# A hybrid attention block on eight cores: norm gains applied in the split of the weights instead of to the tokens

### What is the reference?

```python
def rmsnorm(x, g):
    y = x * lax.rsqrt(jnp.mean(x * x, axis=-1, keepdims=True) + EPS)
    return y * g

def reference(x, mem, g_mix, w_in, ...):          # x (1, 1024, 1024), mem (1, 256, 1024), f32
    h = rmsnorm(x, g_mix)
    proj = h @ w_in                               # (1024, 5896): columns of all branches and gates
    qa, ka, va, qf, kf, vf, fl, qm, gl = jnp.split(proj, SPLIT_POINTS, axis=-1)
    ya = swa_attention(rmsnorm(qa), rmsnorm(ka), va, ...) @ w_o_swa      # window of 128
    yf = forgetting_attention(rmsnorm(qf), rmsnorm(kf), vf, ...) @ w_o_fox   # all earlier tokens
    mk, mv = jnp.split(rmsnorm(mem, g_mem) @ w_mem_kv, 2, axis=-1)
    ym = memory_attention(rmsnorm(qm), rmsnorm(mk), mv) @ w_o_mem
    gates = sigmoid(gl + b_gate)                  # three gates of 1024
    x = x + (gates[0] * ya + gates[1] * yf + gates[2] * ym) @ w_out
    u = square(relu(rmsnorm(x, g_mlp) @ w_mlp_up))
    return x + u @ w_mlp_down
```

### What does the change do?

The gains `g_mix` and `g_mem` are no longer multiplied into the tokens and the memory. They are given as the scale of ScalarE's copy and as the scalar of VectorE's subtraction when a weight piece is split. A piece with several 128-row blocks beside one another needs one instruction for each, so a `swakv` piece is split in four parts and a `memk` or `memv` piece in two; a `kv` or `gate` piece has one. The query weights are not split, so `x_whole`, now without a gain, gets it in a second GpSimd instruction. The transposes of the forgetting attention's queries come behind piece `qm` 1 in place of `qm` 0.

```diff
-    ("qm", 0): [("raw", J_QA), SPLIT, ("turn", "job", J_QF)],
-    ("qm", 1): [SPLIT],
+    ("qm", 0): [("raw", J_QA), SPLIT],
+    ("qm", 1): [("turn", "job", J_QF), SPLIT],
...
-    ("gate", 1, 4): [SPLIT, ("prev_gain",)],
+    ("gate", 1, 4): [SPLIT],
...
-    ("gate", 2, 2): [SPLIT, ("x_prev",), ("mem_gain", 0)],
-    ("gate", 2, 3): [("gather", 7), ("out", 7), ("dup", J_QM), SPLIT, ("mem_gain", 1)],
+    ("gate", 2, 2): [SPLIT, ("x_prev",)],
+    ("gate", 2, 3): [("gather", 7), ("out", 7), ("dup", J_QM), SPLIT],
...
-        WHOLE_STEPS = 1
+        WHOLE_STEPS = 2
...
+        def scaled_parts(n, first=0):
+
+            kind, *a = PIECES[n]
+            at, parts = {"kv": (G_MIX + a[0], 1), "gate": (G_MIX + a[-1], 1), "swakv": (G_MIX + 4 * a[0], 4), "memk": (G_MEM + 2 * a[0], 2),
+                         "memv": (G_MEM + 2 * a[0], 2), "up": (G_MLP + a[-1], 1)}.get(kind, (None, 1))
+            wide = width(n) // parts
+            return [(slice(i * wide if i else first, (i + 1) * wide), None if at is None else vecs[:, at + i:at + i + 1]) for i in range(parts)]
...
                         gp.tensor_tensor(x_whole, xt_own.hi.bitcast(F32), xt_own.lo.bitcast(F32), ALU.add).then_inc(x_whole_done, 1)
+                        pool.wait_ge(x_whole_done, 1)
+                        gp.tensor_tensor(x_whole, x_whole, gain(G_MIX, KD, P), ALU.mult).then_inc(x_whole_done, 1)
...
-                    elif what == "x" and tuple(a) in POOL_GAINS:
-                        j, half = a
-                        ks = X_PART[half]
-                        pool.wait_ge(xt_first[j][half], 16)
-                        gp.tensor_tensor(xt(j).landed[:, ks], xt(j).landed[:, ks], gain(G_MIX + ks.start, 2, P), ALU.mult
-                                         ).then_inc(x_gained_pool, 1)
-                    elif what == "prev_gain":
-                        pool.wait_ge(prev_landed, 16)
-                        gp.tensor_tensor(xt_prev.landed, xt_prev.landed, gain(G_MIX, KD, P), ALU.mult).then_inc(c_gained, 1)
-                    elif what == "mem_gain":
-                        half, = a
-                        ks = slice(4 * half, 4 * half + 4)
-                        pool.wait_ge(mem_landed, 16)
-                        gp.tensor_tensor(mem_t.landed[:, ks], mem_t.landed[:, ks], gain(G_MEM + 4 * half, 4, M), ALU.mult).then_inc(c_gained, 1)
...
-                act.wait_ge(vecs_landed, 16)
                 for what, *a in TIMELINE:
                     if what == "x":
                         ks, count = x_part(*a)
-                        if tuple(a) in POOL_GAINS:
-                            act.wait_ge(x_gained_pool, POOL_GAINS.index(tuple(a)) + 1)
+                        if a[0] < 2:
+                            act.wait_ge(xt_first[a[0]][a[1]], 16)
                         else:
-                            act.wait_ge(x_gained, max(count - len(POOL_GAINS), 1))
+                            act.wait_ge(xt_landed[(a[0] - 1) % 2], 16 * (a[0] // 2))
...
                         if n == 0:
                             hi, _, landed = w(0, W_FIRST)
+                            act.wait_ge(vecs_landed, 16)
                             act.wait_ge(w_first_landed, 16)
-                            copy(hi, landed).then_inc(w_first_hi, 1)
-                        hi, _, landed = w(n, slice(0 if n else W_FIRST.stop, width(n)))
+                            copy(hi, landed, scale=vecs[:, G_MIX:G_MIX + 1]).then_inc(w_first_hi, 1)
                         act.wait_ge(w_landed[LANDED_AT[n]], 16 * fills(n))
                         if n in HIGH_AFTER:
                             act.wait_ge(w_used, HIGH_AFTER[n] + 1)
-                        if PIECES[n][0] == "up":
-                            copy(hi, landed, scale=up_gain(n)).then_inc(w_hi_done, 1)
-                        else:
-                            copy(hi, landed).then_inc(w_hi_done, 1)
+                        for cut, scale in scaled_parts(n, 0 if n else W_FIRST.stop):
+                            hi, _, landed = w(n, cut)
+                            last = copy(hi, landed, **({} if scale is None else {"scale": scale}))
+                        last.then_inc(w_hi_done, 1)
...
-                        act.wait_ge(c_gained, half + 2)
+                        act.wait_ge(mem_landed, 16)
                         copy(mem_t.hi[:, 4 * half:4 * half + 4], mem_t.landed[:, 4 * half:4 * half + 4]).then_inc(c_hi, 1)
...
-                        act.wait_ge(c_gained, 1)
+                        act.wait_ge(prev_landed, 16)
                         copy(xt_prev.hi, xt_prev.landed).then_inc(c_hi, 1)
...
-                        if j < 2:
-                            dve.wait_ge(xt_first[j][a[1]], 16)
-                        else:
-                            dve.wait_ge(xt_landed[(j - 1) % 2], 16 * (j // 2))
-                        if tuple(a) not in POOL_GAINS:
-                            tt(part_of[2], part_of[2], gain(G_MIX, ks.stop, P), ALU.mult).then_inc(x_gained, 1)
...
-                        hi, lo, landed = w(n, slice(0 if n else W_FIRST.stop, width(n)))
                         dve.wait_ge(w_hi_done, splits(n))
-                        lo_of(lo, landed, up_gain(n) if PIECES[n][0] == "up" else None, hi).then_inc(w_lo_done, 1)
+                        for cut, scale in scaled_parts(n, 0 if n else W_FIRST.stop):
+                            hi, lo, landed = w(n, cut)
+                            last = lo_of(lo, landed, scale, hi)
+                        last.then_inc(w_lo_done, 1)
```

More of the change, by code:

```diff
@@ L496, in block_program @@
         x_whole_done = sem("x_whole_done")
-        x_gained, x_gained_pool, x_hi, x_lo, x_squared, x_stat = (sem(f"x_{k}") for k in ("gained", "gained_pool", "hi", "lo", "squared", "stat"))
+        x_hi, x_lo, x_squared, x_stat = (sem(f"x_{k}") for k in ("hi", "lo", "squared", "stat"))
         w_landed = [sem(f"w_landed{i}") for i in range(PLACES + len(ROOMS))]
@@ L512, in block_program @@
         prev_landed, mem_landed, bias_landed, bias_ready = sem("prev_landed"), sem("mem_landed"), sem("bias_landed"), sem("bias_ready")
-        c_gained, c_hi, c_lo = sem("c_gained"), sem("c_hi"), sem("c_lo")
+        c_hi, c_lo = sem("c_hi"), sem("c_lo")
         swav_hi, swav_lo, memv_hi, memv_lo = sem("swav_hi"), sem("swav_lo"), sem("memv_hi"), sem("memv_lo")
@@ L520, in gain @@
             return vecs[:, at:at + count].unsqueeze(2).to_broadcast([P, count, tokens])
-        def up_gain(n):
-            at = G_MLP + PIECES[n][2]
-            return vecs[:, at:at + 1]
+        def scaled_parts(n, first=0):
[4 more added lines that the diff above has]
+            return [(slice(i * wide if i else first, (i + 1) * wide), None if at is None else vecs[:, at + i:at + i + 1]) for i in range(parts)]
         index = {piece: n for n, piece in enumerate(PIECES)}
@@ L545, in xt @@
             return xt_own if j == 0 else xt_slot[(j - 1) % 2]
-        POOL_GAINS = [(j, part) for part in range(4) for j in range(2)][1:]
         X_PART = [slice(k, k + 2) for k in range(0, KD, 2)]
@@ L1403, in _ @@
                             dve.wait_ge(w_first_hi, 1)
-                            tt(lo, landed, hi.bitcast(F32), ALU.subtract).then_inc(w_first_lo, 1)
-                        hi, lo, landed = w(n, slice(0 if n else W_FIRST.stop, width(n)))
+                            lo_of(lo, landed, vecs[:, G_MIX:G_MIX + 1], hi).then_inc(w_first_lo, 1)
                         dve.wait_ge(w_hi_done, splits(n))
-                        lo_of(lo, landed, up_gain(n) if PIECES[n][0] == "up" else None, hi).then_inc(w_lo_done, 1)
+                        for cut, scale in scaled_parts(n, 0 if n else W_FIRST.stop):
+                            hi, lo, landed = w(n, cut)
+                            last = lo_of(lo, landed, scale, hi)
+                        last.then_inc(w_lo_done, 1)
                     elif what == "kvout":
```

### What did one profiled run look like?

The page is one execution under the profiler, slowest core; times in us unless marked ns, Lnnn a source line. Parts: engine busy times, 40 slices in busy tenths (PEclk is TensorE's granted clock), DMA queues, the critical chain, the costliest instruction groups (busy, mean ns, idle before and its releaser), DMA issues.

```text
span 375.8 us, 5265 instructions; the slowest of 8 cores (372.7 to 375.8 us)
## 1 busy us (share of the span) xinstructions
PE 356.5 (95%) x1896; PEld 301.4 (80%) x1896; DVE 296.9 (79%) x386; ACT 245.3 (65%) x359; POOL 72.6 (19%) x85
## 2 busy tenths in 40 slices
PE   5899999999999999999988999899999999999995
PEld 5798989999985468888868788787777888888873
DVE  1666564565567998799889986998989999997892
ACT  2557464364537468597669885863859989776780
POOL 2414243685342400003052202000001000000000
PEclk9899999999999999999999999999999999999999
DMA  7991341566899999897898995599999999999921
GB/s 122 289 312 72 116 154 43 182 212 167 250 274 274 296 282 260 230 325 205 236 338 290 205 293 149 159 295 334 266 323 328 291 326 308 311 324 327 341 98 57
DMA packets 32998, 90.78 MB, mean 242 GB/s; under 512 B 3587, under 2 KB 6828, under 8 KB 32716
## 3 DMA queue, kind: packets, MB, share of 16 engines
q1 hardware_dynamic: 30428, 85.20, 74.8%
q10 hardware_dynamic: 2544, 5.24, 5.3%
HBM read 87.80 MB, written 2.11 MB: 239 GB/s over the span
## 4 chain that ended last, share of the span: by engine, by line
PE 46%; DVE 21%; DMA 12%; POOL 6%; issue 5%; ACT 5%; SPq 3%; ACTq 0%; POOLq 0%; DVEq 0%
PE psum L648 12%; PE psum L649 12%; PE psum L650 12%; DVE w_lo L1360 6%; DMA w_landed<-in_w_mlp_down 5%; DMA xt_slot_landed<-in_x_feat 5%; PE psum L882 4%; PE psum L744 3%; POOL head_rstd L1065 2%; DVE dup L1454 2%; DMA row_slot<-in_x_rows 2%; ACT w_hi L1144 1%; POOL decay L1094 1%; POOL head_rstd L1063 1%; PE psum L713 1%
## 5 line engine op out<-in xcount | busy, mean ns | idle before, releaser
L1360 DVE TENSOR_TENSOR w_lo<-w_landed,w_hi 128x1024 fp32r<-128x1024 f32 (+2 forms) x94 | 114.7, 1247 | 11.4 <-ACT w_hi L1144 11.0
L1144 ACT ACTIVATE w_hi<-w_landed 128x1024 fp32r<-128x1024 f32 (+2 forms) x95 | 96.4, 1050 | 17.4 <-DMA w_landed<-in_w_in 9.1
L648 PE MATMUL psum<-w_hi,xt_slot_hi 128*128 128x384 f32 x168 | 55.2, 328 | 1.3 <-DVE xt_slot_lo L1398 0.9
L650 PE MATMUL psum<-w_hi,xt_slot_lo 128*128 128x384 f32 x168 | 54.2, 323 | 0.0
L649 PE MATMUL psum<-w_lo,xt_slot_hi 128*128 128x384 f32 x168 | 54.2, 323 | 0.0
L1361 DVE SCALAR_TENSOR_TENSOR w_lo<-w_landed,vecs,w_hi 128x1024 fp32r<-128x1024 f32 x32 | 39.4, 1279 | 3.6 <-ACT w_hi L1144 3.5
L1144 ACT ACTIVATE w_hi<-w_landed,vecs 128x1024 fp32r<-128x1024 f32 x32 | 34.9, 1146 | 4.7 <-DMA w_landed<-in_w_mlp_up 2.8
L1063 POOL TENSOR_SCALAR head_rstd<-head_ssq 128x8 f32<-128x8 f32 (+1 forms) x13 | 10.1, 779 | 127.9 <-DVE head_ssq L1441 127.8
L648 PE MATMUL psum<-w_hi,xt_own_hi 128*128 128x512 f32 (+3 forms) x80 | 30.5, 381 | 4.2 <-DVE w_lo L1404 2.1
L648 PEld LDWEIGHTS psum<-w_hi,xt_slot_hi 128*128 128x128 f32 x168 | 32.0, 190 | 2.1 <-DVE xt_slot_lo L1398 1.1
L649 PEld LDWEIGHTS psum<-w_lo,xt_slot_hi 128*128 128x128 f32 x168 | 32.0, 191 | 0.0
(11 more groups left out here) (251 smaller groups left out, 761.2 us busy)
## 6 DMA issues: line engine op xcount, KB each, us to landing
w_landed<-in_w_in SPq DMA_DIRECT2D x38, 512.0 KB, 7.0
w_landed<-in_w_mlp_up SPq DMA_DIRECT2D x32, 512.0 KB, 20.4
w_landed<-in_w_mlp_down SPq DMA_DIRECT2D x32, 512.0 KB, 20.2
w_landed<-in_w_mem_kv SPq DMA_DIRECT2D x8, 512.0 KB, 11.5
w_landed<-in_w_out SPq DMA_DIRECT2D x8, 512.0 KB, 12.4
w_landed<-in_w_in SPq DMA_DIRECT2D x7, 516.0 KB, 12.1
row_slot<-in_x_rows SPq DMA_DIRECT2D x7, 512.0 KB, 7.4
xt_slot_landed<-in_x_feat SPq DMA_DIRECT2D x6, 512.0 KB, 5.3
```

The costliest lines, as they stand in the source:

```text
L648: mm(out, a_hi, b_hi, start=first, stop=False)
L650: return mm(out, a_lo, b_hi, start=False, stop=last)
L1144: copy = lambda out, src, **scale: nc.scalar.activation(out, src, ACT.Copy, **scale)
L1360: return tt(out, psum_part, hi.bitcast(F32), ALU.subtract)
```

### How long did it take before?

| | |
|---|---|
| time, median of 3 runs (lowest) | 377.27 us (376.45) |
| profiled execution: time; span of its slowest core | 377.56; 375.8 us |
| TensorE busy | 356.5 us (95%) |
| VectorE; ScalarE; GpSimd busy | 296.9; 245.3; 72.6 us |
| VectorE, ScalarE, GpSimd busy from 190 to 210 us | 19.0; 16.3; 7.4 of 20 us |
| TensorE busy from 0 to 10, 10 to 20, 20 to 40 us | 5.6; 8.4; 19.6 us |
| TensorE, granted clock from 10 to 20 us; else | 0.83; 0.99 or 1.00 |
| first matmul with `x_whole` starts | 110.2 us |
| low half by VectorE, 128x256; 128x1024 | 0.41 to 0.42; 1.2 us |
| high half by ScalarE, 128x256; 128x1024 | 0.40; 1.05 us |

### What did the forecast say?

TensorE, busy 356.5 of 375.8 us, was taken as the bound, so only its gaps could fill. Terms 0.5 + 0.8 + 0.4 + 1.6 + 0.5 - 0.6 = 3.2 us off 377.3 us gave 374.0 us, range 371.4 to 376.4 us.

### Faster or slower?

Run time went down by 0.73%.

| | before | after |
|---|---|---|
| time, median of 6 runs each (lowest) | 376.96 us (375.88) | 374.25 us (373.14) |
| ratio after to before, 95% interval | | 0.9927 (0.9908 to 0.9947) |
| spans of the eight cores, profiled execution | 372.7 to 375.8 us | 367.3 to 373.3 us |
| median span of cores 0 to 3; of cores 4 to 7 | 374.1; 374.5 us | 368.8; 369.8 us |

The change takes 2.7 us off the time, 0.7%, where 3.2 us was forecast. The time is that of the slowest core. In the profiled executions the mean span of the eight cores fell by 4.5 us and that of the slowest by 2.5 us, so the cores lie further apart than before.

A forecast was written before the change was run, and what follows sets the result against it.

The forecast's parts named there:

- Start and key stage: Token gains gone from VectorE: 0.5 us less wait for the first weight low half, 0.8 us at the xt_slot_lo wait.
- the start itself: Program start: without the 0.43 us token gain, TensorE's 2.1 us wait for the first weight low half shrinks about 0.5 us.
- Moved query transposes: Forgetting queries' transposes: moving them saves perhaps 0.4 us of the 0.6 us of shorter waits for VectorE's dup.
- The memory's scaling: At 195 us: without GpSimd's scaling beside VectorE, TensorE's wait for dup falls from 2.2 to 0.6 us, 1.6 us back.
- the gate sums: Behind the dup wait at 195 us: perhaps 0.5 us more saved once GpSimd no longer scales the memory.
- Parts of the splits: swakv in four, memory pieces in two: near 2.4 us more VectorE work between 190 and 215 us, 0.5 us seen.
- The second GpSimd pass over the unsplit tokens: x_whole, between 107.8 and 110.2 us: an added pass of 2.0 to 2.4 us just fits, costing 0.1 us.

### Why was the prediction right in its total and wrong in its terms?

The forecast was 374.0 us, between 371.4 and 376.4 us; 374.25 us was measured. The sum was made of gains at the start and in the key stage, at the moved query transposes and at the memory's scaling, less the price of splitting pieces in parts: 3.2 us, which taken off 377.3 us is 374.1 and not 374.0 us. The total fits by luck: 1.1 of the 2.7 us come from the end of the program, which was not in the sum, and terms that missed cancel.

**Main cause of the outcome.** The largest gain on a core is ahead of the memory's matmuls, where the median core needs 64.6 us in place of 67.3 us, because GpSimd no longer multiplies the memory's gain beside VectorE at 195 us. Taking this away alone shortened the stretch ahead of the memory's matmuls from 67.3 to 64.1 us, and putting it back in the changed kernel lengthened it from 64.6 to 67.9 us: 3.2 us each way. GpSimd multiplications that nobody waited for, in the same place of the changed kernel, stretched VectorE's 128x512 multiply from 0.69 to 1.42 us and made the stretch 2.7 us longer, so it is contention between the two engines and not a dependency. Before the change that multiply took 2.38 us and TensorE waited 2.2 us for it. The Trainium skill, page "SBUF — State Buffer", section "SBUF: two separate sides", says that a GpSimd instruction that reads SBUF and a VectorE instruction with two SBUF inputs exclude one another for a whole instruction. The trace agrees: the stretched VectorE instructions read two SBUF operands, and 0.69 us became 2.38 us beside a GpSimd instruction of about 2.1 us.

**What of it reaches the time.** The slowest core sets the time, and of its 2.7 us about 1.1 us are the shorter end of the program, which has nothing to do with the changed work (see below). That leaves about 1.6 us for the work. With the memory's part changed alone the kernel took 1.1 us less, which is the shorter end and nothing more; with all but the memory's part it took 1.6 us less, so 0.5 us beside the end. Both parts together give 1.1 us more than these two sum to, and why is not shown. Each of these figures is uncertain by 0.4 to 0.8 us to either side, so the split between the two parts is rough.

**Start and key stage (forecast 1.3 us): right.** The first matmul with the whole tokens comes 1.2 us earlier in the median of the cores and 1.4 us in the mean. TensorE's 0.9 us wait for a token slot's low half is gone, and on the slowest core it waits for nothing from 20 to 100 us. The first pieces' landing differs by 2 us from core to core, and on the slowest cores TensorE's two waits for the first weight low halves come to 3.6 us before and 3.8 us after, so the 0.5 us put down to the start itself is not shown. The gain of the whole term holds beyond this pair: in the profiled executions of five other kernels the mean is 109.2 to 109.6 us with the tokens' gains as before (three kernels) and 107.8 to 108.7 us with them moved to the weights (two).

**Moved query transposes (forecast 0.4 us): wrong, it is 0.** The forecast took 0.4 us out of 0.6 us of short waits for VectorE's multiply. Those two waits, 0.3 us each, stood at transposes of keys, at 87 and 108 us; the wait at the query transposes, at 129 us, was another row, of 0.84 us. It did go. But the first transposes of probabilities then wait 0.7 us for ScalarE, and from the first query matmul to them it is 29.94 us with the move and 29.90 us without. With the transposes moved and nothing else changed the wait was passed on in the same way. The step that failed was to count a wait that goes without asking who waits next: the probabilities come behind the same transposes, by way of VectorE and ScalarE.

**The memory's scaling (forecast 1.6 us, and 0.5 us at the gate sums): the mechanism was right, the size too small.** It is worth 3.2 us ahead of the memory's matmuls. The forecast took the one wait for VectorE's multiply, 2.2 us less the 0.6 us that would stay; 0.9 us stayed. VectorE lost 1.7 us in the multiply and 1.7 us more in two low halves behind it, and TensorE met the second delay in later waits. The wait at the gate sums did not shrink by 0.5 us; it was 1.3 us before and 1.2 us after. With one scaled instruction for each piece it is 0.3 us, so the splits in parts took that gain. The whole 3.4 us of stretched VectorE time would have been the better estimate, as VectorE was busy 19 of 20 us there.

**Parts of the splits (forecast 0.5 us lost): too small.** Their price on VectorE, 2.4 us, was right: the two pieces of the window's keys and values (`swakv`) take 3.25 us for 2.35 us, and the eight memory pieces 1.41 us for 1.22 us each. The forecast let 0.5 us of it be seen and left out ScalarE. There the same pieces cost 3.32 us for 2.03 us and 1.33 us for 1.06 us each, about 3.5 us in all, and on cores that are late ScalarE became the limit of the memory stage. In the first 6 us of that stage it was full before as well (5.94 us, after 5.97 us). The next 6 us, of the kernel before (core 2) and of the changed one (core 5), show the difference (length; busy TensorE matmuls, weight loads, VectorE, ScalarE, GpSimd; clock; DMA share; GB/s):

```profile
213.60:219.60 6.00, 6.00 (x32) 4.98 (x31) 4.16 (x7) 3.77 (x6) 0.00 (x0) 1.00 0.97 209
```

```profile
210.50:216.50 6.00, 5.29 (x26) 4.10 (x25) 4.42 (x9) 5.97 (x11) 0.90 (x1) 1.00 0.99 302
```

ScalarE goes from 3.77 to 5.97 of 6 us, and TensorE, which had no gap, gets one of 0.7 us. On an early core (3) ScalarE is busy for 5.54 us there and TensorE has no gap. With every such piece scaled in one instruction (its other rows' gains left out) the kernel took 1.4 us less than the changed one, against the kernel before on the same chip each. That is the price of the parts as measured; it rests on three runs, and the two intervals touch. Late cores still needed 31.7 to 32.5 us for the memory stage, so the parts are only some of what they lose.

**The second GpSimd pass over the unsplit tokens (`x_whole`; forecast 0.1 us): right, it just fits.** On the slowest core it ended at 109.3 us and the first matmul came at 109.5 us, with no wait; on every core 0.15 us lay between it and TensorE's first use.

**Not foreseen: late cores keep little of the gain.** The forecast treated the eight cores as one. On cores whose weights land late ScalarE now waits for the memory's weights (2.1 us on the slowest core, 3.5 us on the slowest where the memory's part was changed alone), and since it has no room behind that, the memory stage takes 33.1 and 33.7 us there instead of 31.1 us. Before, ScalarE waited 3.4 us there for GpSimd, which hid most of the landing: one core still waited 1.5 us for the weights after that, and its memory stage took 30.6 us like the others'. So with the memory's part changed alone the median core's span fell by 3.2 us over all runs and the slowest core's by 1.2 us only, no more than the shorter end gives by itself. The three late cores of that kernel had a granted clock of 0.83, 0.83 and 0.66 between 10 and 20 us, but its earliest core had 0.83 too, so the clock alone does not make a core late.

**Not foreseen: the end.** From the last store's issue to the end of the span it takes 2.1 us where it took 3.2 us. With the work of the kernel before and 64 idle waits more in the programs of four engines the end was shorter by the same 1.1 us and the kernel at 0.9963 of its time. Of the 2.7 us, about 1.6 us is thus the change's own work, half of the 3.2 us forecast.

### What carries over to other kernels?

Beside GpSimd instructions, count all the VectorE time that they stretch, and not only the one wait that the trace shows, when VectorE has no idle time there. A scale that is folded into a split costs little while one instruction covers a piece (128x1024: ScalarE 1.15 us for 1.05 us, VectorE 1.28 us for 1.22 us); in parts it costs more, on both engines that touch the piece, so read the busy share of each of them in that stage. Ask of every wait that goes who waits next on the same chain, and, with several cores, whether the latest core's transfers were hidden behind it. Look up at which place of the program a row of waits stands before it is counted for another.

### What did the runs show that was not expected?

- GpSimd is stretched in turn: its 128x4 scale-and-add, which takes 0.2 us elsewhere, took 2.2 us beside VectorE's low halves before the change and 2.3 us after it.
- A change that leaves the last store alone can shift the end by 1.1 us. A packet of the instruction queue ran at the end of the store's data, 1.4 to 1.5 us behind its issue, on all cores of the kernel before and of the one with eight waits more on SyncE (end 3.1 to 3.7 us), and not there on any core of the changed kernel, of the one with the memory's part alone, of the one with all but that part, and of the one with 64 idle waits on four engines (2.1 to 2.6 us). That the lengths of programs decide is shown by the last of these; that the packet's place is what costs the time is argued from where it lies.
